# RWKV sequence and decode in one block, and the first weight chunk of each stage split in four parts

### Which function is being tuned?

```
x <- x + W_out( sum_i sigmoid(m_i) * (branch_i * silu(z_i)) @ W_br_i )
A: RWKV-7, 8 heads x 64, a matrix state S per head:
   S <- S * w - (S kk)(kk * a)^T + v k^T ;  y = S r
   prompt: S starts at zero and runs over 512 tokens
   sample: each of 8 sequences starts from its own stored S and runs over 4 tokens
B: stick-breaking attention, 8 heads x 64
C: dilated window attention, 3 groups x 6 heads x 64
```

### What does the change do?

Two things are changed.

The sequence block and the decode block become one. On PE a tile of the prompt now carries one pair p of the sample: turn_out(p-1), the first product's scores and turn_in(p) follow S of the even chunk; the reads and the second product's scores stand between Y and S of the odd chunk; the output writes and X stand after the tile's attention. All sample scores are made once, at the block's start. The two products of a tile's scores share one pair of PSUM banks, the tile's output has one bank instead of two, and the state's copies one buffer each instead of two. `g1m` and `vm` are made on POOL instead of DVE. SP's sixteen cache copies are put between the loads and stores of states, and the stores of the prompt's state come last.

In `Split`, the first chunk of a stage is cast and subtracted in four parts of two k-tiles, and PE waits for each part as it comes to its k-tiles.

```diff
+FIRST_PARTS = 4
...
+                self.first_seen = 0
+
+            def ready(self, i):
+
+                return FIRST_PARTS + i
+
+            def parts(self, i, kts):
+
+                if i:
+                    return [slice(0, kts)]
+                n = KT // FIRST_PARTS
+                return [slice(n * j, n * j + n) for j in range(FIRST_PARTS)]
...
-                    a.copy(self.w[0][:, i % 2, 0:kts, 0:w], weights(a, n)[:, 0:kts, 0:w]).then_inc(self.w_hi, 1)
+                    for k in self.parts(i, kts):
+                        a.copy(self.w[0][:, i % 2, k, 0:w], weights(a, n)[:, k, 0:w]).then_inc(self.w_hi, 1)
 
             def weights_lo(self, v, i):
                 if i < len(self.chunks):
                     n = self.chunks[i]
                     _, _, w, kts = CHUNKS[n]
                     self.free(v, i)
-                    v.wait_ge(self.w_hi, i + 1)
-                    hi = self.w[0][:, i % 2, 0:kts, 0:w].bitcast(F32)
-                    v.tensor_tensor(self.w[1][:, i % 2, 0:kts, 0:w], weights(v, n)[:, 0:kts, 0:w], hi, ALU.subtract).then_inc(self.w_lo, 1)
+                    for j, k in enumerate(self.parts(i, kts)):
+                        v.wait_ge(self.w_hi, self.ready(i) if i else j + 1)
+                        hi = self.w[0][:, i % 2, k, 0:w].bitcast(F32)
+                        v.tensor_tensor(self.w[1][:, i % 2, k, 0:w], weights(v, n)[:, k, 0:w], hi, ALU.subtract).then_inc(self.w_lo, 1)
 
             def terms(self, pe, k):
 
                 if self.x_seen == k:
                     self.x_seen += 1
                     pe.wait_ge(self.x_renewed, self.x_seen)
+                if self.first_seen < FIRST_PARTS and k == KT // FIRST_PARTS * self.first_seen:
+                    self.first_seen += 1
+                    pe.wait_ge(self.w_lo, self.first_seen)
                 return ((0, 0), (1, 0), (0, 1))
...
-                pe.wait_ge(self.w_lo, i + 1)
+                if i:
+                    pe.wait_ge(self.w_lo, self.ready(i))
...
             load_states(sp, 1)
-            e.keep_cache(sp, 1)
-            e.keep_cache(sp, 0)
+            e.keep_cache(sp, 1, range(4))
+            sp.wait_ge(t_mm, 1)
+            load_states(sp, 2)
+            e.keep_cache(sp, 1, range(4, 8))
+            sp.wait_ge(t_mm, 2)
+            load_states(sp, 3)
+            store_states(0)
+            e.keep_cache(sp, 0, range(4))
+            store_states(1)
+            e.keep_cache(sp, 0, range(4, 8))
+            store_states(2)
+            store_states(3)
...
+            def turn_in(p):
+                pe.wait_ge(s_in[p % 2], 32 * (p // 2 + 1))
+                if p:
+                    pe.wait_ge(b_done, 2 * p)
+                for b in range(8):
+                    last = pe.transpose(half_bank(b // 4)[:, b % 4, :], SN[:, p % 2, b, :], e.ident[:, :])
+                last.then_inc(t_mm, 1)
+
+            def turn_out(p):
+                pe.wait_ge(ds_done, p + 1)
+                for b in range(8):
+                    last = pe.transpose(half_bank(b // 4)[:, b % 4, :], SS[:, b, :], e.ident[:, :])
+                last.then_inc(b_mm, 1)
+
+            def sample_reads(p):
+                pe.wait_ge(t_done, 2 * (p + 1))
+                pe.wait_ge(gm_done, p + 1)
+                if p:
+                    pe.wait_ge(dy_done, p)
+                for b in range(8):
+                    last = pe.matmul(dec_u, G1m[:, b, :], SS[:, b, :], start=(b == 0), stop=(b == 7))
+                last.then_inc(du_mm, 1)
...
+            def sample_writes(p):
+                pp = slice(p * P, (p + 1) * P)
+                pe.wait_ge(du_done, p + 1)
...
+                last.then_inc(dy_mm, 1)
+                pe.wait_ge(um_done, p + 1)
+                pe.wait_ge(vm_done, p + 1)
+                for b in range(8):
+                    o = half_bank(b // 4)[:, b % 4, :]
+                    pe.matmul(o, beT[0:NDEC, 4, pp], Um[:, b, :], start=True, stop=False)
+                    last = pe.matmul(o, kaT[0:NDEC, 4, pp], Vm[:, b, :], start=False, stop=True)
+                last.then_inc(x_mm, 1)
...
+            sample_scores()
             for ck in range(NCHUNK):
...
+                if q == 1:
+                    sample_reads(tile)
+                    scores(tile, 1)
...
                 last.then_inc(s_mm, 1)
                 if q == 0:
                     if tile:
...
+                        turn_out(tile - 1)
+                    scores(tile, 0)
+                    turn_in(tile)
+                else:
...
+                    sample_writes(tile)
...
+            turn_out(3)
...
+            def outputs(tile):
+                a.wait_ge(y_mm, tile + 1)
+                a.copy(ya[:, :, tile * P:(tile + 1) * P], ps[:, Y_BANK, :].rearrange("p (a t) -> p a t", a=4)).then_inc(y_done, 1)
+                a.wait_ge(dy_mm, tile + 1)
+                a.copy(ya[:, tile, SEQ:NT], dec_y).then_inc(dy_done, 1)
+
+            def take_in(p):
+                a.wait_ge(t_mm, p + 1)
+                for half in range(2):
+                    a.copy(SS[:, 4 * half:4 * half + 4, :], half_bank(half)).then_inc(t_done, 1)
+
+            def take_out(p):
+                a.wait_ge(b_mm, p + 1)
+                if p:
+                    a.wait_ge(s_stored, 32 * p)
+                for half in range(2):
+                    a.copy(SO[:, 4 * half:4 * half + 4, :], half_bank(half)).then_inc(b_done, 1)
+
             for tile in range(TT):
-                a.wait_ge(y_mm, tile + 1)
-                a.copy(ya[:, :, tile * P:(tile + 1) * P], ps[:, 1 + tile % 2, :].rearrange("p (a t) -> p a t", a=4)).then_inc(y_done, 1)
+                if tile:
+                    outputs(tile - 1)
+                    take_out(tile - 1)
+                take_in(tile)
+            outputs(TT - 1)
             a.wait_ge(f_mm, 1)
             a.wait_ge(s_done, NCHUNK + 1)
-            a.copy(upd[:, :], ps[:, 0, :]).then_inc(f_done, 1)
+            a.copy(upd[:, :], ps[:, U_BANK, :]).then_inc(f_done, 1)
+            take_out(TT - 1)
...
+            def sample_state(p):
+                D(v, v.tensor_tensor(SS[:, :, :], SS[:, :, :], x4, ALU.add))
+                v.tensor_tensor(SS[:, :, :], SS[:, :, :], pc[:, p, 8:16].unsqueeze(2).to_broadcast([P, 8, P]), ALU.mult).then_inc(ds_done, 1)
...
+                if q == 0:
                     if tile:
-                        v.wait_ge(y_mm, tile)
-                    for n in range(2):
-                        for hh in range(2):
-                            v.tensor_tensor(at[n][:, :, :].rearrange("p (a hh) t -> p hh a t", hh=2)[:, hh],
-                                            ps[:, 4 + 2 * n + hh, :].rearrange("p (a t) -> p a t", a=4),
-                                            K["upto"][:, :].unsqueeze(1).to_broadcast([P, 4, P]), ALU.mult).then_inc(at_done, 1)
-                v.wait_ge(s_mm, ck + 1)
-                up4 = upd[:, :].rearrange("p (a t) -> p a t", a=4)
-                D(v, v.tensor_tensor(up4, ps[:, 3, :].rearrange("p (a t) -> p a t", a=4), bd4, ALU.mult))
-                D(v, v.tensor_tensor(ST[:, :, :], ST[:, :, :], up4, ALU.add))
-                v.tensor_tensor(ST[:, :, :], ST[:, :, :], pc[:, :, ck:ck + 1].to_broadcast([P, 4, P]), ALU.mult).then_inc(s_done, 1)
-                v.wait_ge(s_done, ck + 2)
+                        sample_state(tile - 1)
+                    state_step(ck)
+                    masked_scores(tile, 0)
+                else:
+                    v.wait_ge(du_mm, tile + 1)
+                    if tile:
+                        v.wait_ge(x_mm, tile)
+                    v.tensor_tensor(Us[:, :], dec_u, g2[0:NDEC, 4, tile * P:(tile + 1) * P], ALU.add).then_inc(du_done, 1)
+                    v.wait_ge(du_done, tile + 1)
+                    v.tensor_tensor(Um, Us[:, :].unsqueeze(1).to_broadcast([NDEC, 8, P]), rowb, ALU.mult).then_inc(um_done, 1)
+                    masked_scores(tile, 1)
+                    state_step(ck)
+                    v.wait_ge(x_mm, tile + 1)
+                    D(v, v.tensor_tensor(x4, x4, K["bones"][:, :].unsqueeze(1).to_broadcast([P, 8, P]), ALU.mult))
+            sample_state(TT - 1)
...
+                    g.wait_ge(x_mm, p)
+                g.tensor_tensor(Vm, vT[0:NDEC, 4, p * P:(p + 1) * P].unsqueeze(1).to_broadcast([NDEC, 8, P]),
+                                K["rowb"][0:NDEC, :].unsqueeze(2).to_broadcast([NDEC, 8, P]), ALU.mult).then_inc(vm_done, 1)
```

More of the change, by code:

```diff
@@ L1039, in _, with store_states @@
         def _(sp):
+            def store_states(p):
+                sp.wait_ge(b_done, 2 * (p + 1))
+                for hh in range(2):
+                    R = slice(64 * hh, 64 * hh + 64)
+                    e.store(sp, e.O["a_wkv_sample"][e.l][:, 2 * p + hh].rearrange("b i j -> i b j"),
+                            SO[R, :, 64 * hh:64 * hh + 64], s_stored)
             sp.wait_ge(z_done, 1)
@@ L1050, in _, with scores @@
             e.stores_done(sp)
+            sp.wait_ge(s_stored, 128)
```

(37 more changed lines are left out.)

216 lines of the change are left out of this document (57 added, 159 removed).

### What did one profiled run look like?

The page is one execution under the profiler, slowest core; times in us unless marked ns, Lnnn a source line. Parts: engine busy times, 40 slices in busy tenths (PEclk is TensorE's granted clock), DMA queues, the critical chain, the costliest instruction groups (busy, mean ns, idle before and its releaser), DMA issues. The chain is left out here.

```text
span 3168.8 us, 57293 instructions
## 1 busy us (share of the span) xinstructions
PE 2639.0 (83%) x23978; PEld 2288.5 (72%) x23978; DVE 1230.5 (39%) x1876; ACT 888.0 (28%) x1324; POOL 167.3 (5%) x260
## 2 busy tenths in 40 slices
PE   4978988776998778999958899887769977689998
PEld 3878877453887556999857788774538875579998
DVE  4554423232665532222345544322316655322223
ACT  2331023541332532111124311235313325221111
POOL 0012010100111000000000210101001110000000
PEclk9988778896999988999978986788969989889999
DMA  4103332046223084455332042320552230934552
GB/s 137 57 16 98 120 90 89 0 152 202 71 76 100 13 227 122 158 180 174 114 104 65 4 137 84 87 88 1 172 182 72 77 102 10 236 113 161 199 180 95
DMA packets 256946, 345.48 MB, mean 109 GB/s; under 512 B 31800, under 2 KB 215322, under 8 KB 255100
## 3 DMA queue, kind: packets, MB, share of 16 engines
q1 hardware_dynamic: 256684, 341.76, 34.8%
HBM read 322.65 MB, written 102.68 MB: 134 GB/s over the span
## 5 line engine op out<-in xcount | busy, mean ns | idle before, releaser
L391 PE MATMUL ps<-x_hi,w_hi 128*128 128x272 f32 x2656 | 799.9, 301 | 58.0 <-DVE w_lo L375 55.0
L391 PE MATMUL ps<-x_hi,w_lo 128*128 128x272 f32 x2656 | 784.9, 296 | 0.0
L391 PE MATMUL ps<-x_lo,w_hi 128*128 128x272 f32 x2656 | 783.7, 295 | 0.0
L391 PEld LDWEIGHTS ps<-x_hi,w_hi 128*128 128x128 f32 x2656 | 519.9, 196 | 70.4 <-DVE w_lo L375 56.4
L391 PEld LDWEIGHTS ps<-x_lo,w_hi 128*128 128x128 f32 x2656 | 519.8, 196 | 1.7
L391 PEld LDWEIGHTS ps<-x_hi,w_lo 128*128 128x128 f32 x2656 | 518.4, 195 | 0.0
L375 DVE TENSOR_TENSOR w_lo<-ring,w_hi 128x2048 fp32r<-128x2048 f32 (+1 forms) x124 | 222.4, 1798 | 392.9 <-ACT w_hi L366 375.3
L366 ACT CAST w_hi<-ring 128x2048 fp32r<-128x2048 f32 (+1 forms) x124 | 185.7, 1503 | 413.4 <-DMA ring<-in_w_in_dram 295.6
L407 PE MATMUL ps<-w_hi,x_hi 128*128 128x256 f32 (+1 forms) x480 | 136.4, 284 | 11.5 <-DVE x_lo L2489 11.5
L407 PE MATMUL ps<-w_hi,x_lo 128*128 128x256 f32 (+1 forms) x480 | 136.8, 285 | 0.0
L407 PE MATMUL ps<-w_lo,x_hi 128*128 128x256 f32 (+1 forms) x480 | 135.8, 283 | 0.0
(11 more groups left out here) (353 smaller groups left out, 4219.7 us busy)
## 6 DMA issues: line engine op xcount, KB each, us to landing
ring<-in_w_in_dram SPq DMA_DIRECT2D x58, 1024.0 KB, 5.7
c_rows<-in_cache_c_kv_dram SPq DMA_DIRECT2D x40, 768.0 KB, 15.8
ring<-in_w_in_dram SPq DMA_DIRECT2D x58, 512.0 KB, 4.1
out_c_kv_sample_dram<-in_cache_c_kv_dram SPq DMA_DIRECT2D x16, 1524.0 KB, 21.4
pages_early<-in_cache_b_k_dram SPq DMA_DIRECT2D x64, 256.0 KB, 3.4
pages_early<-in_cache_b_v_dram SPq DMA_DIRECT2D x64, 256.0 KB, 3.3
c_rows<-in_cache_c_kv_dram SPq DMA_DIRECT2D x32, 384.0 KB, 11.5
b_qkv<-in_cache_b_v_dram SPq DMA_DIRECT2D x40, 256.0 KB, 3.3
```

The costliest lines, as they stand in the source:

```text
L391: last = pe.matmul(o[:, half, 0:HALF], self.w[w][:, i % 2, k, c * P:(c + 1) * P], self.x[x][:, k, half * HALF:(half + 1) * HALF], start=(k ...
```

### What were the times without the change?

| | us |
|---|---|
| median of 3 runs (lowest to highest) | 3163.76 (3159.16 to 3167.05) |
| the profiled execution | 3170.37 |
| its span, first to last instruction | 3168.8 |
| PE busy, both layers | 2639.0 (83%) |
| DVE busy | 1230.5 (39%) |
| ACT busy | 888.0 (28%) |

### Did it help?

The edit saved 1.6% of the run time.

| | before | after |
|---|---|---|
| median, first measurement | 3165.4 us (4 runs) | 3117.2 us (4 runs) |
| ratio, with its 95% interval | | 0.9841 [0.9811, 0.9871] |
| measured again (e8) | 3161.7 us (9 runs) | 3115.9 us, ratio 0.9861 [0.9846, 0.9876] |
| from the memset that opens the block to the last mask, two layers (before: sequence and decode) | 130.7 and 131.7 us | 114.7 and 114.8 us |
| PE's wait for `w_lo` at the eight stage starts | 55.0 us | 40.0 us |

The change made the kernel 1.4 to 1.6% faster, 44 to 50 us. The profiled execution after took 3103.3 us, the shortest of its runs; the next were at 3117 to 3120. So its own difference to the profiled one of before, 67 us, is larger than that of the medians.

A forecast was written before the change was run, and what follows sets the result against it. PE, busy nearly throughout both blocks, was taken as the bound, its clock deciding the gain. Block less tail, 29 us, plus split, 17.4, made 46.4 off the 3163.8 median: 3117 us, range 3082 to 3154.

The forecast's parts named there:

- The block: Merged block: the last pair's X ends 115.4 us after the start, against 130.7 and 131.7 before.
- The start with the first tile: Merged block's opening: 0.5 us memset, 1.4 sample scores, then a first tile of 28.3 that starts at low clock.
- A tile without a fall: Merged block: a tile takes 22.9 us if PE's clock stays high.
- The low stretch: Each merged tile: low clock from inside X until turn_out, scores, turn_in and U costs 5.5 us more, giving 28.4.
- Waits in the block: Merged tile: PE stalls some 0.6 us at turn_out, 0.3 at turn_in, 0.3 at the attention; other hand-offs cost nothing.
- The tail: After the block: SP issues two prompt-state stores last, which takes back 1.3 us in each layer.
- The split: Eight stage starts: PE starts 1.46 or 2.90 us sooner after casting in quarters, 17.4 us in all.
- Never falls: Rival for the merged block: clock stays high, X ends 96 us after the start, 3079 us in all; chance 0.12.
- Returns in the reads: Rival for the merged block: clock returns later, 32.2 us a tile, block gains nothing, 3148 us in all; chance 0.20.
- stays low: Rival for the merged block: low clock throughout, 40 us a tile, 3207 us in all; chance 0.10.
- Hand-offs of 2 to 4 us: Rival for the merged block: engine hand-offs cost 2 to 4 us a tile more, 3130 to 3150 us; chance 0.08.
- the 29 us of block and tail: Merged block in two layers: 31.6 us gained, less 2.6 for the later stores.

The follow-up runs named there:

- e8: The changed kernel itself, timed once more beside the kernel before: 3115.9 us, ratio 0.9861.
- e1: The changed kernel with the merged block alone, without the split of the first chunk: 3138.4 us, 0.9938 of the kernel before.
- e9: The changed kernel with the eight four-column matmuls in two groups of four, X left as it is: 3090.2 us, 0.9781 of the kernel before.
- e5: The kernel before with only the split of the first chunk in four parts: 3143.1 us, 0.9942 of the kernel before.
- e7: The changed kernel with X stacked into eight 64-row products and four-column matmuls in two groups of four: 3057.7 us, 0.9675 of the kernel before.
- e2: The changed kernel with four-column matmuls mixed into reads and scores, and X into the attention: 3202.7 us, 1.0147 of the kernel before.

### Why was the prediction right?

It said 3117 us; 3117.2 and 3115.9 were measured. What it said would happen did happen: the clock fell once in each tile and came back before the reads. That the time came out to the microsecond is luck, since terms missed both ways. By its steps:

- **The block, 115.4 us to the last X.** Measured 114.7 in both layers, as a sum of two misses. The start with the first tile was put at 30.2 us (0.5, 1.4 and 28.3) and took 26.3 in the profile. 2.2 of that is the clock, which came back at 290.9, 3.5 us after the start, and not in turn_in; where it came back in turn_in or later (e1, e8's second layer) the first tile took 28.5. Another 1.0 is that memset and sample scores ran beside each other: U began 0.86 us after the memset's start, where 1.9 was put. The three further tiles were put at 28.4 and took 29.1 to 29.7.
- **A tile without a fall, 22.9 us.** Right: e9's tile at 1.00 took 23.39, of which its four changes of form, at 0.13, are 0.5.
- **The low stretch, 5.5 us a tile.** This is the term that was mis-sized: 29.6 - 22.9 = 6.7. The fall came a fourth to a half of the way through X, not at two thirds, so X took 6.4 us in the first tile (307.13 to 313.50) and 5.9, 5.4 and 6.2 in the others, not 4.85, and the scores ran wholly at the low clock in two of the three tiles that have a turn_out (2.0 us; 1.5 in the last). The place of the return was right in each tile: in the run of turn_out, scores and turn_in, before the reads. The Trainium skill (TensorE: Matmul & The Clock Gate, Part 4, PE-mode transpose) says that a transpose does not count as busy in the same way, and the prediction drew from it a return in the reads. The returns at 325.1, 355.8 and 383.1 came before the reads and do not bear that out; since scores ran between the transposes each time, they do not show by themselves that transposes count, as the row at 1614 does. One reading of the prediction holds for the first layer alone: in the sequence before, the clock came back during the scores there, but in the second layer at 1877.5, in the U behind them.
- **Waits in the block, 0.6 us a tile and little else.** PE waited 0.26 us three times for the masked scores and 0.32 once for the state; DVE, ACT and POOL held up nothing more. Turn_out's 0.6 us was not seen, since it runs at the low clock, as the text said; at full clock in e9 it was 0.34.
- **The tail, 1.3 us later in each layer.** Measured 1.17: from the last mask to the next stage's first cast 12.50 us, before 11.33. The two stores of the prompt's state, now last, are in SP's timeline, which answers to the earlier trace rows:

```profile
409.04 1.30 SPq L256 DMA_DIRECT2D out_a_wkv_sample_dram<-state_out  x2
410.52 1.39 SPq L256 DMA_DIRECT2D out_a_wkv_prompt_dram<-upd  x2
```

- **The split, 17.4 us.** Measured 17.4 in e5. PE's first product came 1.5 us after ACT's first cast where 1.3 was put, but 4.65 and 4.27 had stood there before where 4.20 was put. In the changed kernel PE's wait fell by 15.0 (55.0 to 40.0), since the later tail adds 1.2 to the wait in each layer.
- **The rivals.** Never falls: the changed kernel did fall, and e7 shows what that case needed. Returns in the reads, stays low: not seen in any tile of the changed kernel (the sum of the former, with the block giving nothing, is 3149 and not 3148). Hand-offs of 2 to 4 us: not seen.
- **What was not forecast.** The runs of one kernel differ by up to some 20 us, in part in stages whose instructions are unchanged: from their first product to the next block's memset the inverse blocks took 101.6 and 101.9 us in the profile before, 98.4 and 98.6 after, 100.4 and 100.6 in e8, 101.5 and 101.3 in e5. Their granted clock lay between 0.88 and 0.92 and does not order them (0.91 at 101.9 and at 98.4); the cause stays open. For the same reason the 29 us of block and tail are shown by rows (30.5 in the profiled execution after, 26 in e1) and not by e1's time, 20.

### What carries over to other kernels?

A busy PE can still be a slow PE: look at the granted clock beside each list of thin matmuls (four moving columns, 32 rows), and count what a fall costs until the return, not only the list itself. Break such lists up in a few groups between full products, or halve them by stacking short contractions in one product; do not interleave matmuls of different forms one by one, because each change cost 0.13 us at full clock and, between other forms, 0.4 at half. When a sum comes out right to a microsecond, check its terms: here errors of 3.9 and 3.3 us in each layer of the profiled execution cancelled.

### What did the runs show of the hardware that was not expected?

- Changing between matmuls that use the array differently cost 0.13 us a change at 2.4 GHz (64*128 and 128*128) and 0.4 at 1.2 GHz (128*64 and 32*128), both in e2.
- Eight products of 64 rows did the work of sixteen of 32 in 1.98 us at full clock, in place of 3.76 (310.56 to 314.32 in e9).
- PE fell to half the clock while it was busy 113.6 of 114.7 us, inside a list of matmuls of four columns or 32 rows; with that list shortened and broken up the clock was 1.00 over 84 us (e7).
- The same instructions got the clock back 3.5 or 10.8 us after the block's start, 2.2 us of time, from one execution or layer to the next.
